# Adding the squares of a norm in pairs of tiles on GpSimd ahead of the sum on TensorE

## The chip, the cores and the metric

One Trainium2 chip, all 8 cores. Each core runs the same program on its own share: one prompt sequence of 2048 tokens, and 16 of the 128 sample sequences with 8 tokens each (128 tokens). There is no exchange between cores. The metric is the device time of the slowest core in microseconds (us).

## What is computed

One layer of a hybrid decoder, for a prompt group and a sample group with the same weights, and a final norm. Cut to what matters here:

```python
def rmsnorm(x, g):
    var = mean(x * x, axis=-1)                  # over 1024 channels
    return x * rsqrt(var + 1e-6) * g

x = x + 0.5 * swiglu(rmsnorm(x, g1))            # w_gate, w_up 1024x2816, w_down 2816x1024
h = rmsnorm(x, g2)                              # mixer: w_in 1024x1536, conv + scan, pooling
x = x + concat(y_lru, y_pool) @ w_out
x = x + cross_attend(rmsnorm(x, g3), mk, mv)    # 4 heads over 256 memory tokens
x = x + 0.5 * swiglu(rmsnorm(x, g4))
y = rmsnorm(x, g5)
```

So every token passes five norms of x, and the 256 memory tokens one norm of their own.

## The kernel before

**Layout.** x lies transposed in SBUF: channels on the 128 partitions in 8 tiles, tokens along the free axis. The tokens are cut into five blocks: A0, A1, B0, B1 with 512 prompt tokens each and S with the 128 sample tokens. A norm of one block squares the 8 tiles of x into a bf16 buffer `sq` (8 tiles of 512, or 128 for S; the buffers are hM or yM, hS for the sample block), on ScalarE (`square_a`, L533) or VectorE (`square_v`, L763), whichever is free. TensorE then multiplies the constant matrix `onesm` (all 1/1024) with each of the 8 tiles and accumulates them in one PSUM bank (`norm_sum`, L333 to L338, recorded at L307, where the helper `group` issues every matmul). The bank then holds the mean square of each token on every partition. ScalarE makes Ln (L540) and Exp (L542) of it, which gives 1/sqrt, and VectorE multiplies x with gain and that factor (`norm_apply`, L773), two tiles per step.

There are 25 such norms, five for each block: F1 (ahead of the first feed-forward part), M (mixer), X (cross attention), F2 (second feed-forward part) and Z (final). A norm's name is kind and block: F1A0, XB1, ZS. The memory norm (`mem_sum`) has a function of its own.

**Work and its order.** The feed-forward parts run in four phases: first part for A (A0, A1, S), first part for B, second part for A, second part for B with S. Beside them run "side" strands: block after block the mixer and cross attention (A0 and A1 during the second phase, B0, B1 and S during the third). Matmuls of the feed-forward part fill TensorE whenever no side work is ready, in groups of 8 (gate, up) or 7 to 8 (down) matmuls, each group into one of 8 PSUM banks.

Weights come as slabs of 128x2048 (f32 in HBM, 512 KB as bf16 in SBUF) into 8 slab buffers (`load`, L1014 to L1019). GpSimd issues these loads, since they cast; before the change this is nearly all that GpSimd does. A load waits on GpSimd for the last matmul that used the buffer. Three streams of loads (feed-forward, side, sample) share GpSimd's queue, with 4, 3 and 2 slabs in flight at most.

**The planner.** The order on every engine is made when the kernel is built. All work is written as generators ("strands", in `walk`) that yield what they need: an engine, events, PSUM banks, a slab. `Conductor.choose` runs a cost model (`Meter`): each engine has a clock, each event a time, and the next step is the one that can start first, with ties (within 0.15 us on TensorE, 0.05 us elsewhere) broken by rank. The order so found is then fixed, and each engine issues its steps in it, waiting on semaphores in that order. So where a step takes longer on the chip than the model says, its engine's queue stands still behind it. In the model a wait costs 0.12 us, a load 0.55 us on GpSimd, and `vector` n elements at 0.96 GHz with 146 cycles of overhead.

The strands of the norm: `squares` (L1454 ff.) asks for each tile's square as soon as its x tile is there and notes in `at_last` the last square on each engine; `summed` (L1472 ff.) asks for TensorE when those are done, and then for ScalarE; `products` asks for VectorE four times. After a norm in the middle of a block, x tiles come from the evictions of 8 output groups (`wout_x`, `wo_x`, `down_x`), so the squares follow these one by one.

Of the kernel before, what the change touches and what calls it, by code (L numbers as in the profile page):

```python
# [7 lines left out]
BF16 = mybir.dt.bfloat16  # L8
AF = mybir.ActivationFunctionType
ALU = mybir.AluOpType  # L10
# [5 lines left out]
WIDTH = {"A0": 512, "A1": 512, "B0": 512, "B1": 512, "S": 128}  # L16
# [5 lines left out]
WINS = (2, 4, 8, 16)  # L22
HC, HP = 3, 15
NSLAB = 8
SLAB = 2048

PE, ACT, DVE, POOL, SP = "PE", "ACT", "DVE", "POOL", "SP"
# [24 lines left out]
def allocate(nc, es):  # L52
    C = Chip()

    def din(name, shape):
        return nc.dram_tensor(name, shape, F32, kind="ExternalInput").ap()
# [6 lines left out]
    C.hist_d = din("hist", [128, 1216])  # L63
    C.ck_d = din("ck", [16, 128, SLAB])
    C.cv_d = din("cv", [16, 128, SLAB])
    C.W = {}
    for nm, n in (("f1gu", 22), ("f1d", 12), ("win", 6), ("wout", 4), ("wq", 4), ("wk", 4), ("wv", 4), ("wo", 4), ("f2gu", 22), ("f2d", 12)):
        C.W[nm] = din(nm, [n, 128, SLAB])
    C.gains_d = din("gains", [128, 48])
# [9 lines left out]
    def sb(name, shape, dtype=F32):  # L79
        return es.enter_context(nc.sbuf_tensor(name, shape, dtype))  # L80
# [6 lines left out]
    C.R = sb("R", [128, 7872])  # L87
    C.slabs = [sb(f"slab{i}", [128, SLAB], BF16) for i in range(NSLAB)]
    C.kT = sb("kT", [128, 8, 256], BF16)
# [40 lines left out]
    def rs(off, n):  # L130
# [24 lines left out]
    sems = ["full%d" % b for b in range(8)] + ["free%d" % b for b in range(8)]  # L155
    sems += ["w%d" % i for i in range(NSLAB)]
    sems += ["const", "bd", "xp0", "xp1", "xp2", "xp3", "xinA1", "xinS", "xinB0", "xinB1", "memin", "histin", "kout", "vout0", "vout1", "vout2", "vout3",
             "yout", "stout", "sout", "zero", "prep", "lamx", "lam", "sqa", "sqd", "ln", "rs", "h", "tanh", "hist", "cv", "cvb", "keep", "psum", "dl",
             "decay", "tb", "clip", "mult", "scan", "state", "y", "max", "pn", "kb", "kst", "part"]
    C.S = {n: es.enter_context(nc.semaphore("s_" + n)) for n in sems}  # L160
    return C
# [6 lines left out]
class Program:  # L168
# [34 lines left out]
    def norm_sum(self, nid, b, sq, slot, squared): pass  # L203
# [69 lines left out]
    def turned_s(self, ai, g, slot): pass  # L273
    def wo_x(self, b, d, slot): pass
    def setup_p(self): pass
    def load(self, slab, key, src, n, after): pass
    def pool_consts(self): pass
    def setup_s(self): pass
# [11 lines left out]
class TensorProgram(Program):  # L290
# [42 lines left out]
    def norm_sum(self, nid, b, sq, slot, squared):  # L333
        C, W = self.C, WIDTH[b]
        for k in squared:
            self.pe.wait_ge(*self.ev(*k))
        ps = self.room(slot)
        self.group(ps[:, 0:W], [(C.onesm[:], sq[:, c, 0:W]) for c in range(8)]).then_inc(*self.filled(slot, "sum", nid))  # L338

    def mem_sum(self, slot):  # L340
        C = self.C
# [664 lines left out]
class PoolProgram(Program):  # L1006
    def setup_p(self):
# [2 lines left out]
        e.wait_ge(*self.ev("ident0"))  # L1010
        e.affine_select(C.ident_f[:], C.ident_f[:], [[-1, 128]], ALU.not_equal, 1.0, base=0, channel_multiplier=1).then_inc(*self.up("zero", "ident"))

    def load(self, slab, key, src, n, after):
        i, k = slab  # L1014
        for a in after:
            self.pool.wait_ge(*self.ev(*a))
        if k:
            self.pool.wait_ge(*self.ev("slabend", i, k - 1))
        self.pool.dma_start(out=self.C.slabs[i][:, 0:n], in_=src[:, 0:n]).then_inc(*self.dma("w%d" % i, "slab", key))  # L1019
# [102 lines left out]
class Meter:  # L1122
# [26 lines left out]
        return self.vector(out, not isinstance(s, float))  # L1149

    def tensor_tensor(self, out, a, b, op):
        return self.vector(out)

    def tensor_scalar(self, out, a, s1, s2, *ops):
        return self.vector(out, not isinstance(s1, float), True)
# [50 lines left out]
def need(eng, *keys, banks=None, slab=False, hold=(), rank=None):  # L1206
    return Need(eng, keys, banks, slab, hold, rank)
# [19 lines left out]
class Conductor:  # L1227
# [5 lines left out]
    def __init__(self, T, order, board=None, meters=None):  # L1233
        self.T, self.order, self.board, self.meters = T, order, board, meters
        self.bank_n, self.bank_kind = [0] * 8, [""] * 8
        self.slab_n = [0] * NSLAB
        self.strands = []
# [50 lines left out]
    def choose(self):  # L1288
        banks = [self.bank_free(b) for b in range(8)]
        slabs = [self.slab_free(i) for i in range(NSLAB)]  # L1290
        first = {}
# [70 lines left out]
def walk(E, C, K):  # L1362
# [3 lines left out]
    rs = {"A0": Buffer([]), "A1": Buffer([]), "S": Buffer([])}  # L1366
# [77 lines left out]
    def ffn_loads():  # L1444
        out = []
        for F in ORDER:
            for t, (f0, nf) in enumerate(THIRDS):
                out += [((F, "gu", f0 + fl), C.W[F[0] + "gu"][f0 + fl], SLAB) for fl in range(nf)]
                out += [((F, "d", t, dp), C.W[F[0] + "d"][4 * t + dp], 2 * nf * 128) for dp in range(4)]
# [4 lines left out]
    def squares(nid, b, sq, keys, buf=None, fr=()):  # L1454
        fr, waited = list(fr), {}
        for c in range(8):
            g = yield need((ACT, DVE), *keys[c], hold=[buf] if buf is not None and c == 0 else ())
            if buf is not None and c == 0:
                fr = g.fr
            k = fr if g.eng not in waited else []  # L1460
            if waited.get(g.eng) != keys[c]:
                k = k + keys[c]
            waited[g.eng] = keys[c]
            if g.eng == ACT:
                E.square_a(nid, b, c, sq, k)
            else:
                E.square_v(nid, b, c, sq, k)
            at_last[nid, g.eng] = ("sq", nid, c)

    at_last = {}  # L1470

    def summed(nid, b, sq, kind="side"):  # L1472
        squared = [at_last[nid, x] for x in (ACT, DVE) if (nid, x) in at_last]
        g = yield need(PE, *squared, banks=(kind, 1))
        slot = g.slots[0]
        E.norm_sum(nid, b, sq, slot, squared)
        g = yield need(ACT, ("sum", nid), hold=[rs[b]])
        lo, hi = RCOL[b]
        E.norm_rstd(nid, C.rstd[:, lo:hi], hi - lo, slot, g.fr)
# [132 lines left out]
    def block(b, F, rank):  # L1612

        nid = "M" + b
        yield from squares(nid, b, C.hM8, xs(F, 2, b), hM)
        yield from summed(nid, b, C.hM8)
        yield from products(nid, 1, b, lambda c: C.hM8[:, c, :], [("sum", nid)])
        rfr = None
# [31 lines left out]
        yM.give(0, ("wout", b, 7))  # L1650
        nid = "X" + b
        yield from squares(nid, b, C.hM8, xs("mx", b), hM)
        yield from summed(nid, b, C.hM8)
        yield from products(nid, 2, b, lambda c: C.hM8[:, c, :], [("sum", nid)])
        for d in range(8):
# [28 lines left out]
        yM.give(0, ("wofull", b, 7))  # L1684
        nid = nid_of("f2", b)
        yield from squares(nid, b, C.hM8, xs("xa", b), hM)
        yield from summed(nid, b, C.hM8)
        hM.give(0, ("sum", nid))
        yield from products(nid, 4, b, to_hF(b), hF_free(("f2", b[0]), b))
# [43 lines left out]
    def side_loads(blocks):  # L1733
        out = []
        for b in blocks:
            out += [((b, "win", j), C.W["win"][j], SLAB) for j in (4, 5, 0, 1, 2, 3)]
            out += [((b, nm, j), C.W[nm][j], SLAB) for nm in ("wout", "wq", "wo") for j in range(4)]
# [223 lines left out]
def plan(C, T):  # L1961

    board = Board()
    meters = {kind: Meter(kind, board) for kind in (PE, ACT, DVE, POOL, SP)}
    order = []
    T.restart()
    walk(Estimate(C, T, **meters), C, Conductor(T, order, board, meters))
    return order, board, meters


def build_nc():
    nc = bass.Bass("TRN2", target_bir_lowering=False, dynamic_dma_scratch_size=4096)
    with contextlib.ExitStack() as es:
        C = allocate(nc, es)
        T = Tally()
        order, board, meters = plan(C, T)

        def program(kind, engine, e):
            T.restart()
            walk(kind(C, T, **{engine: e}), C, Conductor(T, order))  # L1980

        block = es.enter_context(nc.Block())
        block.tensor(lambda e: program(TensorProgram, PE, e))
        block.scalar(lambda e: program(ScalarProgram, ACT, e))
        block.vector(lambda e: program(VectorProgram, DVE, e))
        block.gpsimd(lambda e: program(PoolProgram, POOL, e))
        block.sync(lambda e: program(SyncProgram, SP, e))
    return nc
# [101 lines left out]
```

## Time and profile before

| | |
|---|---|
| median of 3 runs | 1426.83 us (1426.32 to 1429.49) |
| profiled execution, own time | 1427.61 us |
| its span, slowest core (core 0) | 1426.1 us |
| spans of the eight cores | 1408.3 to 1426.1 us |
| TensorE busy | 1363.3 us (96%), 7756 matmuls |
| VectorE / ScalarE / GpSimd busy | 824.7 / 501.4 / 143.3 us |
| mean granted TensorE clock, core 0 | 0.994 of full speed |

The span goes from the first to the last instruction of the slowest core, the execution's own time is 1.5 us longer, and the median of the runs lies 0.8 us under that execution. Busy time is the union of an engine's instructions. A single matmul's duration in the rows (379 ns for 512 columns) holds its passage through the array and overlaps the next one; the pitch of a series is read from the starts of neighbouring groups. "Idle before, releaser" is what the engine waited for.

### The profile page before, as it was taken

To read this page: it belongs to the slowest core of one execution; us is meant where nothing else is said; L and a number is where in the kernel's file an instruction comes from. 1 tells how busy PE (TensorE), PEld (TensorE's weight loads), DVE (VectorE), ACT (ScalarE), POOL (GpSimd) and SP (SyncE) were. 2 spreads that over 40 slices of the span, in tenths; PEclk is the share of its full clock that TensorE was granted. 3 is DMA by queue.
4 is the path that set the end of the run, shared out by engine and by line. 5 is a ranking of instruction groups with operands and counts; after the bars stand their busy time and mean duration, and the time that the engine had idled before them with its cause. 6 is when DMAs were issued, how large, how long until landed. Compare 5 with 4: busy or idle time off the path is not lost.

```text
span 1426.1 us, 23944 instructions; the slowest of 8 cores (1408.3 to 1426.1 us)
## 1 busy us (share of the span) xinstructions
PE 1363.3 (96%) x7756; PEld 670.8 (47%) x7756; DVE 824.7 (58%) x1538; ACT 501.4 (35%) x939; POOL 143.3 (10%) x303
## 2 busy tenths in 40 slices
PE   3979999998999999999999999999999999999996
PEld 1445555544445444454444444444444455555553
DVE  3634454486855677556778557576564774444446
ACT  3411140125534256254438343174254241011123
POOL 1010100001010010101011110111111100000000
PEclk9999999999999999999999999999999999999998
DMA  9479734308555474656487895987989894333303
GB/s 213 94 155 218 134 54 76 66 14 144 94 103 90 74 119 82 104 91 112 85 141 129 129 171 100 162 135 117 158 143 178 146 214 78 64 67 65 66 12 133
DMA packets 44327, 161.61 MB, mean 113 GB/s; under 512 B 5296, under 2 KB 7344, under 8 KB 42672
## 3 DMA queue, kind: packets, MB, share of 16 engines
q0 software_dynamic: 38448, 137.77, 57.6%
q1 hardware_dynamic: 5760, 22.30, 4.7%
q8 instruction: 68, 1.11, 0.3%
q14 instruction: 51, 0.42, 0.1%
HBM read 286.14 MB, written 11.67 MB: 209 GB/s over the span
## 4 chain that ended last, share of the span: by engine, by line
PE 86%; DMA 10%; issue 1%; DVE 1%; ACT 1%; POOL 0%; SPq 0%; DVEq 0%; ACTq 0%; POOLq 0%
PE psb L307 82%; PE psb L426 3%; DMA slab<-win 2%; DMA slab<-wo 2%; DMA slab<-cv 1%; DMA slab<-wk 1%; DMA slab<-wq 1%; DMA slab<-wout 1%; DMA xT<-x 1%; DMA slab<-ck 1%; DVE hF L773 1%; PE psb L458 1%; DMA R<-mem 0%; DVE xT L773 0%; PE psb L492 0%
## 5 line engine op out<-in xcount | busy, mean ns | idle before, releaser
L307 PE MATMUL psb<-hF,slab 128*128 128x512 bf16 (+1 forms) x3520 | 666.8, 348 | 4.1 <-DVE hF L773 4.1
L307 PEld LDWEIGHTS psb<-hF,slab 128*128 128x128 bf16 x3520 | 313.9, 98 | 333.7 <-issue 13.1
L307 PE MATMUL psb<-a,slab 128*128 128x512 bf16 (+1 forms) x1760 | 330.8, 347 | 1.5 <-DVE a L748 1.5
L527 ACT ACTIVATE sgt<-psb 128x512 f32<-128x512 f32 (+1 forms) x220 | 116.8, 532 | 503.9 <-PE psb L307 492.1
L740 DVE SCALAR_TENSOR_TENSOR sgt<-sgt,psb 128x512 f32<-128x512 f32 (+1 forms) x220 | 133.0, 607 | 195.3 <-ACT sgt L527 194.9
L307 PEld LDWEIGHTS psb<-a,slab 128*128 128x128 bf16 x1760 | 157.0, 98 | 163.9 <-issue 2.8
L756 DVE SCALAR_TENSOR_TENSOR xT<-psb,xT 128x512 f32<-128x512 f32 (+1 forms) x240 | 143.1, 609 | 125.4 <-PE psb L307 124.5
L748 DVE TENSOR_TENSOR a<-sgt,psb 128x512 bf16<-128x512 f32 (+1 forms) x220 | 132.3, 607 | 68.0 <-PE psb L307 55.8
L307 PE MATMUL psb<-hM,slab 128*128 128x512 bf16 x640 | 143.7, 382 | 6.6 <-DMA slab<-win 3.5
L533 ACT ACTIVATE hM<-xT 128x512 bf16<-128x512 f32 (+1 forms) x118 | 67.4, 603 | 102.0 <-DVE xT L956 46.8
L307 PEld LDWEIGHTS psb<-hM,slab 128*128 128x128 bf16 x640 | 62.4, 98 | 83.7 <-issue 11.8
L307 PE MATMUL psb<-yM,slab 128*128 128x512 bf16 x256 | 57.2, 379 | 3.9 <-DMA slab<-wo 3.8
L426 PE MATMUL psb<-yM,slab 128*128 128x512 bf16 x256 | 56.9, 379 | 2.0 <-DMA slab<-wout 1.9
L773 DVE SCALAR_TENSOR_TENSOR hF<-xT,gains_s,rstd 128x512 bf16<-128x512 f32 (+1 forms) x80 | 48.8, 665 | 12.0 <-ACT rstd L542 9.0
L307 PE MATMUL psb<-hM,onesm 128*128 128x512 bf16 (+1 forms) x136 | 32.5, 384 | 19.1 <-ACT hM L533 19.0
L773 DVE SCALAR_TENSOR_TENSOR hM<-xT,gains_s,rstd 128x512 bf16<-128x512 f32 x64 | 44.7, 746 | 6.4 <-ACT rstd L542 6.3
L1019 POOL DMA_DIRECT2D slab<-f2gu x44 | 23.2, 528 | 236.4 <-PE psb L307 226.3
L1003 DVE TENSOR_TENSOR xT<-xT,psb 128x512 f32<-128x512 f32 (+1 forms) x40 | 24.1, 607 | 35.8 <-PE psb L307 35.7
L1019 POOL DMA_DIRECT2D slab<-f1gu x44 | 23.4, 535 | 207.6 <-PE psb L307 185.5
L956 DVE TENSOR_TENSOR xT<-xT,psb 128x512 f32<-128x512 f32 (+1 forms) x40 | 24.1, 607 | 33.7 <-PE psb L426 33.7
L307 PEld LDWEIGHTS psb<-yM,slab 128*128 128x128 bf16 x256 | 24.5, 98 | 35.5 <-issue 6.9
L964 DVE TENSOR_REDUCE nmx<-psb 128x2 f32<-128x512 f32 x40 | 25.6, 684 | 26.8 <-PE psb L307 25.4
(159 smaller groups left out, 957.2 us busy)
## 6 DMA issues: line engine op xcount, KB each, us to landing
slab<-f1gu POOLq DMA_DIRECT2D x44, 512.0 KB, 6.1
slab<-f2gu POOLq DMA_DIRECT2D x44, 512.0 KB, 6.9
slab<-win POOLq DMA_DIRECT2D x30, 512.0 KB, 6.7
slab<-wout POOLq DMA_DIRECT2D x20, 512.0 KB, 6.4
slab<-wq POOLq DMA_DIRECT2D x20, 512.0 KB, 6.4
slab<-wo POOLq DMA_DIRECT2D x20, 512.0 KB, 7.1
slab<-ck POOLq DMA_DIRECT2D x16, 512.0 KB, 8.9
slab<-cv POOLq DMA_DIRECT2D x16, 512.0 KB, 8.3
```

The costliest lines, as they stand in the source:

```text
L307: ins = self.pe.matmul(out, l, r, start=(i == 0), stop=(i == len(pairs) - 1))
L426: ins = self.pe.matmul(ps[:, 0:W], v[:, k, (d % 2) * 128:(d % 2) * 128 + 128], y[:, k, 0:W], start=(i == 0), stop=(i == 7))
L527: e.activation(C.sgt[i][:, 0:W], C.psb[slot[0]][:, 0:W], AF.Tanh, scale=0.5).then_inc(*self.up("tanh", "t", F, t, fl, b))
L533: e.activation(sq[:, c, 0:W], C.X[b][:, c, :], AF.Square).then_inc(*self.up("sqa", "sq", nid, c))
L740: e.scalar_tensor_tensor(s, s, 1.0, C.psb[slot[0]][:, 0:W], ALU.add, ALU.mult).then_inc(*self.taken(slot, "s", F, t, fl, b))
L748: e.tensor_tensor(C.a[:, fl, f0:f0 + W], C.sgt[i][:, 0:W], C.psb[slot[0]][:, 0:W], ALU.mult).then_inc(*self.taken(slot, "a", F, t, fl, b))
L756: e.scalar_tensor_tensor(x, C.psb[slot[0]][:, 0:W], 0.25, x, ALU.mult, ALU.add).then_inc(*self.taken(slot, "x", F, t, b, d))
L773: ins = e.scalar_tensor_tensor(x if dst is None else dst(c), x, C.gains[:, gi, c:c + 1], rs, ALU.mult, ALU.mult)
L956: e.tensor_tensor(x, x, C.psb[slot[0]][:, 0:W], ALU.add).then_inc(*self.taken(slot, "x", "mx", b, d))
L964: ins = e.reduce_max(C.nmx[k][:, 2 * i:2 * i + 2], C.psb[slots[i][0]][:, :].rearrange("p (a m) -> p a m", a=2), axis=AX.X, negate=True)
L1003: e.tensor_tensor(x, x, C.psb[slot[0]][:, 0:W], ALU.add).then_inc(*self.taken(slot, "x", "xa", b, d))
L1019: self.pool.dma_start(out=self.C.slabs[i][:, 0:n], in_=src[:, 0:n]).then_inc(*self.dma("w%d" % i, "slab", key))
```

## The change

For each norm except F1A0, ZB1 and ZS, GpSimd adds tiles of squares in pairs: after the squares of tiles 0 to 3 it adds tiles 2 and 3 onto 0 and 1 in one instruction of 128x1024 elements (2x512; 2x128 for S), and after tiles 4 to 7 it adds tiles 6 and 7 onto 4 and 5. The sum on TensorE waits for both and takes the four tiles 0, 1, 4, 5. The three norms named keep eight matmuls and no pair. The memory norm is as before. The planner's cost model gets a price for the pair (0.0027 us per element and 0.1 us), and a price for a VectorE `tensor_tensor` with two bf16 inputs.

```diff
+WHOLE = ("F1A0", "ZB1", "ZS")
...
     def norm_sum(self, nid, b, sq, slot, squared):
...
-        self.group(ps[:, 0:W], [(C.onesm[:], sq[:, c, 0:W]) for c in range(8)]).then_inc(*self.filled(slot, "sum", nid))
+        tiles = range(8) if nid in WHOLE else (0, 1, 4, 5)
+        self.group(ps[:, 0:W], [(C.onesm[:], sq[:, c, 0:W]) for c in tiles]).then_inc(*self.filled(slot, "sum", nid))
...
 class PoolProgram(Program):
+    def pair(self, nid, b, sq, half, keys):
+
+        C, e, W = self.C, self.pool, WIDTH[b]
+        for k in keys:
+            e.wait_ge(*self.ev(*k))
+        lo = 4 * half
+        e.tensor_tensor(sq[:, lo:lo + 2, 0:W], sq[:, lo:lo + 2, 0:W], sq[:, lo + 2:lo + 4, 0:W], ALU.add).then_inc(*self.up("pair", "pair", nid, half))
...
 class Meter:
     def tensor_tensor(self, out, a, b, op):
-        return self.vector(out)
+        if self.kind == POOL:
+            return self.spend(out.free_size() * 0.0027 + 0.1)
+        return self.vector(out, half=(a.dtype == BF16 and b.dtype == BF16))
...
     def squares(nid, b, sq, keys, buf=None, fr=()):
...
             at_last[nid, g.eng] = ("sq", nid, c)
+            if c % 4 == 3 and nid not in WHOLE:
+                K.begin(paired(nid, b, sq, c // 4, [at_last[nid, x] for x in (ACT, DVE) if (nid, x) in at_last]), PAIR_RANK)
...
+    PAIR_RANK = (1,)
+
+    def paired(nid, b, sq, half, squared):
+        yield need(POOL, *squared)
+        E.pair(nid, b, sq, half, squared)
+
     def summed(nid, b, sq, kind="side"):
-        squared = [at_last[nid, x] for x in (ACT, DVE) if (nid, x) in at_last]
+        if nid in WHOLE:
+            squared = [at_last[nid, x] for x in (ACT, DVE) if (nid, x) in at_last]
+        else:
+            squared = [("pair", nid, 0), ("pair", nid, 1)]
```

## Rows read from the trace of the kernel before

**Rows 1.** The page: span, and busy time, share and count by engine.
```profile
span 1426.1 us, 23944 instructions; the slowest of 8 cores (1408.3 to 1426.1 us)
PE 1363.3 (96%) x7756; PEld 670.8 (47%) x7756; DVE 824.7 (58%) x1538; ACT 501.4 (35%) x939; POOL 143.3 (10%) x303
```
**Rows 2.** TensorE's own waits: waited for, total us, times, longest us.
```profile
PE psb L307 <- DMA slab<-wk: 8.7, 2, 6.2
...
PE psb L307 <- DMA slab<-wo: 3.8, 4, 1.9
PE psb L307 <- DMA slab<-win: 3.5, 2, 3.1
```
**Rows 3.** The sums' matmuls by shape: count, busy us, mean ns, idle before.
```profile
L307 PE MATMUL psb<-hM,onesm 128*128 128x512 bf16 x128 | 31.9, 394 | 17.8 <-ACT hM L533 17.7
...
L307 PE MATMUL psb<-yM,onesm 128*128 128x512 bf16 x32 | 7.6, 379 | 0.0
...
L307 PE MATMUL psb<-hS,onesm 128*128 128x128 bf16 x32 | 2.4, 219 | 0.0
```
**Rows 4.** Timeline of TensorE: start us, length us, work; a wide and an S sum.
```profile
34.22 0.61 PE L307 MATMUL psb<-hS,onesm 128*128 128x128 bf16 x8
34.66 18.77 PE L307 MATMUL psb<-hF,slab 128*128 128x512 bf16 x104
...
199.23 1.89 PE L307 MATMUL psb<-hM,onesm 128*128 128x512 bf16 x8
200.96 6.24 PE L307 MATMUL psb<-hF,slab 128*128 128x128 bf16 x40
```
**Rows 5.** GpSimd's groups, smallest ones: shapes, count, busy us, mean ns.
```profile
L1028 POOL MEMSET invc<- 128x1 f32 x26 | 1.1, 98 | 0.5
...
L1011 POOL TENSOR_SCALAR_AFFINE_SELECT ident_f<-ident_f 128x128 f32<-128x128 f32 x1 | 0.3, 287 | 0.2 <-POOL ident_f L1009 0.2
```
**Rows 6.** VectorE's groups with two inputs in SBUF: squares and products.
```profile
L773 DVE SCALAR_TENSOR_TENSOR hM<-xT,gains_s,rstd 128x512 bf16<-128x512 f32 x64 | 44.7, 746 | 6.4 <-ACT rstd L542 6.3
...
L763 DVE TENSOR_TENSOR hM<-xT 128x512 bf16<-128x512 f32 x18 | 11.5, 687 | 20.2 <-DMA xT<-x 11.0 <-PE psb L307 9.1
```
**Rows 7.** Timelines of ScalarE and TensorE at norm XA1: last square, sum, what follows.
```profile
589.84 0.63 ACT L533 ACTIVATE hM<-xT 128x512 bf16<-128x512 f32 x1 [1.10 <-DVE xT L956]
...
591.80 1.89 PE L307 MATMUL psb<-hM,onesm 128*128 128x512 bf16 x8
...
607.56 0.81 PE L307 MATMUL psb<-hM,slab 128*128 128x512 bf16 x3
```
**Rows 8.** Timeline of GpSimd in that stretch; DMA issues: KB, us to landing.
```profile
585.66 0.53 POOL L1019 DMA_DIRECT2D slab<-wq  x1 [6.54 <-issue]
...
591.00 0.53 POOL L1019 DMA_DIRECT2D slab<-f1gu  x1 [0.97 <-PE psb L307]
...
slab<-f1gu POOLq DMA_DIRECT2D x44, 512.0 KB, 6.1
```
**Rows 9.** The stages with the tightest loads: PE, PEld, DVE, ACT, POOL busy, clock, DMA share, GB/s.
```profile
850.00:950.00 100.00, 96.35 (x534) 44.75 (x531) 67.15 (x127) 38.85 (x76) 12.67 (x24) 1.00 0.78 133
950.00:1100.00 150.00, 145.06 (x849) 68.29 (x850) 85.24 (x154) 68.89 (x137) 22.97 (x44) 1.00 0.88 148
```
**Rows 10.** Timelines at the end: ScalarE's last square of ZB0, its sum, VectorE's products.
```profile
1396.58 0.63 ACT L533 ACTIVATE hM<-xT 128x512 bf16<-128x512 f32 x1 [0.88 <-DVE xT L756]
...
1398.48 1.89 PE L307 MATMUL psb<-hM,onesm 128*128 128x512 bf16 x8
...
1404.42 1.41 DVE L773 SCALAR_TENSOR_TENSOR xT<-xT,gains_s,rstd 128x512 f32<-128x512 f32 x2
...
1415.02 7.48 DVE L773 SCALAR_TENSOR_TENSOR xT<-xT,gains_s,rstd 128x512 f32<-128x512 f32 x16
```
**Rows 11.** Timeline of VectorE around norm MB0: products for hF between evictions.
```profile
713.33 1.41 DVE L773 SCALAR_TENSOR_TENSOR hF<-xT,gains_s,rstd 128x512 bf16<-128x512 f32 x2
714.65 0.68 DVE L756 SCALAR_TENSOR_TENSOR xT<-psb,xT 128x512 f32<-128x512 f32 x1
```

More of the change, by code:

```diff
@@ L157, in allocate @@
     sems += ["const", "bd", "xp0", "xp1", "xp2", "xp3", "xinA1", "xinS", "xinB0", "xinB1", "memin", "histin", "kout", "vout0", "vout1", "vout2", "vout3",
-             "yout", "stout", "sout", "zero", "prep", "lamx", "lam", "sqa", "sqd", "ln", "rs", "h", "tanh", "hist", "cv", "cvb", "keep", "psum", "dl",
+             "yout", "stout", "sout", "zero", "prep", "lamx", "lam", "sqa", "sqd", "pair", "ln", "rs", "h", "tanh", "hist", "cv", "cvb", "keep", "psum", "dl",
              "decay", "tb", "clip", "mult", "scan", "state", "y", "max", "pn", "kb", "kst", "part"]
@@ L275, in setup_p, with pair @@
     def setup_p(self): pass
+    def pair(self, nid, b, sq, half, keys): pass
     def load(self, slab, key, src, n, after): pass
```

## The prediction

> **What bounds the kernel now.** The page comes first: TensorE is busy for 1363.3 of 1426.1 us, VectorE for 824.7, GpSimd for 143.3 [rows 1]. So TensorE sets the time, and a microsecond of matmuls taken away is worth up to a microsecond, if nothing else steps into its place. Its own waits come next: the greatest single one lies at the start, ahead of norm F1A0, and the rest goes mostly to weight slabs on their way: 8.7 + 3.8 + 3.5 = 16.0 us for three kinds of slab [rows 2]. No sum in the middle of the run has waited for its squares: all 17.7 us of idle time of the sums' largest group fall on the first one, the two others have 0.0 [rows 3]. The feed-forward work fills TensorE while a norm's chain runs beside it. Last I read the places where a norm meets its successor, on ScalarE, TensorE and GpSimd [rows 4, 7, 8, 10, 11].
>
> **What is removed.** The sums are 128 + 32 matmuls of 512 columns and 32 + 8 of 128 columns: 20 wide norms and 5 of block S [rows 3]. F1A0 and ZB1 stay whole among the wide ones, ZS among those of S. So 18 wide norms lose four matmuls each and 4 narrow ones lose four each. A wide sum of eight takes from 199.23 to 200.96, 1.73 us, so four less are 0.865 us. A narrow one takes from 34.22 to 34.66, 0.44 us, so four less are 0.22 us [rows 4]. Saved: 18 x 0.865 + 4 x 0.22 = 16.45 us of TensorE, at full clock. The weight loads that go with them lie under the matmuls [rows 1] and count nothing more.
>
> **What is added.** 36 additions of 128x1024 bf16 and 8 of 128x256 on GpSimd. The trace has no GpSimd operation with two inputs in SBUF. The nearest is the affine select: 287 ns for 128 elements, against 98 ns for a memset of one [rows 5], so (287 - 98) / 128 = 1.48 ns for an element read once. For 1024 elements this gives 0.1 + 1.5 = 1.6 us with one input, and 3.1 us if the second is read after the first. Bounds: VectorE adds 512 in 0.687 us [rows 6], so 1.2 us from below, and the affine select's 287 ns eight times, with both inputs read in turn, 4.6 us from above. I take 2.4 us, between one reading and two of the row that is nearest (same engine, SBUF to SBUF). GpSimd then gains 36 x 2.4 + 8 x 0.7 = 92 us and stands at 235 of 1426 us: no bound in the sum, only in its order. By the Trainium skill, GPSIMD Engine Reference, section 3.1, a two-input add of 2048 f32 elements takes 4497 ns; half of it, an estimate, is 2.25 us, and the sum would come out the same.
>
> **The chain of a norm gets longer.** Half 0 is added while the later tiles are still evicted and is hidden. Half 1 starts after the last square: semaphore, 2.4 us, semaphore, then a sum that is 0.865 us shorter. So Ln starts some 1.8 us later. Is TensorE then idle? In XA1 the last square ends at 590.47 and the sum starts at 591.80; the first matmul on its result is at 607.56, and down and gate groups fill the time between [rows 7]. The planner knows of the pair and prices it at 1024 x 0.0027 + 0.1 = 2.86 us, so it places the sum after another group or two of main work. With 2.4 us on the chip the pair is done earlier than planned, and the cover of now (1.33 us from square to sum in XA1, 1.27 in ZB0 [rows 7, 10], of which some 0.25 is the semaphore) is kept. Cost: 0.3 us over all norms. If the cover is gone, the price is the slower rival below.
>
> **GpSimd's queue.** Behind the waiting pair stand the loads. Around XA1 they are at 585.66 and 591.00 [rows 8]. Half 1 would stand between 590.7 and 593.1, so the load of 591.00 goes up to 2.1 us later. It is a gate slab, with four slabs of its stream in flight, each of 16 matmuls for each of two blocks (6.9 us at 0.216 us each), so some 14 us of cover are left against a landing after 6.1 us [rows 8]. The wq slabs were issued earlier and are used from 607.56 [rows 7]. Where loads are tight (850 to 1100 us, TensorE idle for 3.65 + 4.94 = 8.6 us, DMA share 0.78 and 0.88 [rows 9]) four wide sums shorten the time under which a load hides. I give back a third of their 3.5 us there: 1.1 us. SP's queue is not touched.
>
> **VectorE.** Its products and its own squares read two operands from SBUF (0.75 and 0.69 us [rows 6]). Around MB0 products for hF go in twos of 1.41 us between evictions, exactly when half 1 of MB0 would run [rows 11]. No row shows the two engines at once. From below a meeting costs nothing. From above each of the 36 wide pairs holds VectorE for its whole 2.4 us, 86 us on an engine with 600 us of idle time, of which TensorE sees what its five main banks (8.6 us of groups) don't cover. I take 0.1 us for each wide norm, nearer to nothing since few products fall into that window: 1.8 us.
>
> **The end.** ZB0's products start at 1404.42, the last products at 1415.02, and VectorE is nearly full between [rows 10]. With Ln 1.8 us later, VectorE has less to do in the middle and the same at the end: 1.7 us lost. ZB1 and ZS keep their short chain. **The start**: F1A1 has its sum between groups of F1A0's block; nothing is lost or won beyond the matmuls. The new VectorE price in the planner meets no instruction there, since its `tensor_tensor`s have an f32 or PSUM operand, so it costs nothing, and there is no work that has to cover it.
>
> **Sum.** 16.45 - 0.3 - 1.1 - 1.8 - 1.7 = 11.5 us. From the profiled execution's own 1427.6 us this gives 1416.1; the median of the runs is 0.8 us lower, so I predict **1415.3 us**.
>
> **The rivals.**
> - *All of it comes through* (0.15). No give-back, or the new order has fewer slab waits: 1426.8 - 16.5 = 1410.3, down to 1407 if a fifth of the 16.0 us of slab waits goes too. For it: sums never wait now [rows 3]. Against it: the tail [rows 10].
> - *VectorE is held* (0.17 with the next). By the Trainium skill, SBUF — State Buffer, practical consequences, a VectorE instruction with two SBUF inputs contends with a GpSimd instruction that reads SBUF, and the second fully blocks. As a mechanism here: products and squares stand still for up to 2.4 us, evictions queue behind them, and a wide norm costs TensorE 0.4 us rather than 0.1: 5.4 us more, 1420.7. For it: MB0's window [rows 11]; MA0's looks the same. Against it: 42% of VectorE's time is idle [rows 1].
> - *Loads late*: the pair pushes tight side and sample slabs. If eight of the 22 norms hit a tight slab and lose the pair's 2.1 us after its cover of 1 us, that is 8 x 1.1 = 9 us: 1424.
> - *Slower: the pair is longer than its slot* (0.15). The order on TensorE is fixed by 2.86 us. Cover beyond the semaphore is about 1.0 us in the rows. If a pair takes 4.6 us, plus 0.75 us behind a VectorE product, it overruns the plan by 2.5 us, and the sum stands at the head of TensorE's queue for 1.5 us in each of 22 norms: 33 us, less 16.5 saved, 1443. It decides from 16.5 / 22 = 0.75 us of wait per norm, that is from an overrun of 1.75 us or a pair of 4.6 us with nothing else given back, and of 4.4 us with my other terms.
> - *The sums were free anyway* (no change, in the 0.09 below): holds only where TensorE waits right behind a sum, which no row shows in the middle of the run.
>
> **How the numbers follow.** My case (1412 to 1419) has 0.44; all of it 0.15; VectorE or loads partly eating it, still faster than 1424, 0.17; within 0.2% (1424.0 to 1429.7, about what a measurement of this kernel can tell from no change) 0.09; slower 0.15. Faster is 0.44 + 0.15 + 0.17 = 0.76. The range starts at 1408, leaving 0.03 below. Upwards it takes in the partial cases and most of "no change", to 1428, with some 0.16 above it for the slower rival, whose 1443 it doesn't reach.
>
> **What would show it.** In the changed profile: 7756 - 72 - 16 = 7668 matmuls and TensorE busy near 1347 us; 88 onesm matmuls fewer; GpSimd additions of 2 to 3 us, GpSimd busy near 235 us; no wait of TensorE for GpSimd above some tenths; slab waits of TensorE as before within 3 us; Ln about 1.8 us later after the last square. Wrong would be: TensorE waiting for the pair in many norms (pair too long), VectorE instructions of 2 to 3 us in the products (held), or slab waits that grow by 5 us and more (the queue).

## The result, and the profile after

The change makes the kernel faster by 0.24%: ratio 0.9976 (95% interval 0.9968 to 0.9985), 1425.92 us against 1429.49 us, medians of 23 runs each. That is 3.4 us. I had predicted 1415.3 us, 11.5 us less, in a range of 1408 to 1428. The median lies in that range and the sign is right, but the gain is less than a third of the one forecast. (All ratios here are of undisturbed runs; in the others one half of the chip has a lower clock, whatever the kernel.)

The slowest core of the profiled execution is core 2. Its page begins:

```profile
span 1423.1 us, 23743 instructions; the slowest of 8 cores (1407.1 to 1423.1 us)
PE 1342.0 (94%) x7522; PEld 665.5 (47%) x7668; DVE 840.2 (59%) x1531; ACT 503.8 (35%) x946; POOL 228.9 (16%) x347
```

Against [rows 1] (there core 0 was the slowest): weight loads on TensorE fall from 7756 to 7668, the 88 that were to go (146 matmul records are missing from this trace, so its matmul count and busy time are a little low). GpSimd is at 228.9 us; VectorE rose by 15.5 us. So the work is gone, and the time is not. TensorE's own waits show where it stayed (waited for, total us, times, longest us):

```profile
PE psb L309 <- ACT hM L536: 18.8, 2, 17.5
PE psb L309 <- ACT R L551: 9.7, 1, 9.7
PE psb L309 <- DMA slab<-wo: 8.2, 3, 4.4
PE psb L309 <- DMA slab<-wk: 8.1, 2, 6.4
PE psb L309 <- DVE hF L776: 6.4, 4, 3.2
PE psb L309 <- DMA slab<-win: 3.9, 4, 2.8
```

One line had no place in [rows 2]: 9.7 us for ScalarE's squares of the memory tokens (L551), in a single wait. In the kernel before, on the same core, the same wait is 1.6 us long (on the eight cores it is 0 to 2.0 us before, and 6.9 to 9.9 us after):

```profile
PE psb L307 <- ACT R L548: 1.6, 1, 1.6
```

And no line has GpSimd in it: on this core the additions are on time for every sum (on core 4 TensorE waits for one, 0.2 us). The rows of ScalarE say why the memory squares are late. Before, and then after (start, length, work, and idle time before it with its releaser):

```profile
51.64 2.56 ACT L548 ACTIVATE R<-R 128x256 bf16<-128x256 f32 x8 [4.08 <-DMA R<-mem]
```
```profile
59.24 2.58 ACT L551 ACTIVATE R<-R 128x256 bf16<-128x256 f32 x8 [13.99 <-DMA R<-mem]
```

ScalarE waits for the transfer of the memory tokens. The DMA issues (count, KB, us from issue to landing) of the two kernels on this core:

```profile
R<-mem SPq DMA_DIRECT2D x1, 1024.0 KB, 6.9
```
```profile
R<-mem SPq DMA_DIRECT2D x1, 1024.0 KB, 12.8
```

The transfer is issued 1.6 us later (46.32 against 44.69) and itself takes 5.9 us longer. GpSimd's timeline shows what shares the DMA engines with it. Before (core 2), then after:

```profile
16.34 2.11 POOL L1019 DMA_DIRECT2D slab<-f1gu  x4 [13.68 <-DMA xT<-x]
18.41 0.56 POOL L1023 DMA_DIRECT2D bd_s<-bd  x1
...
21.09 1.59 POOL L1019 DMA_DIRECT2D slab<-f1gu  x3 [0.25 <-issue]
49.49 0.53 POOL L1019 DMA_DIRECT2D slab<-f1d  x1 [26.81 <-PE psb L307]
```
```profile
16.52 1.59 POOL L1030 DMA_DIRECT2D slab<-f1gu  x3 [13.84 <-DMA xT<-x]
25.23 2.12 POOL L1022 TENSOR_TENSOR yM<-yM 128x1024 bf16<-128x1024 bf16 x1 [7.12 <-ACT yM L536]
31.23 2.64 POOL L1022 TENSOR_TENSOR yM<-yM 128x1024 bf16<-128x1024 bf16 x1 [3.89 <-DVE yM L766]
33.84 1.28 POOL L1022 TENSOR_TENSOR hS<-hS 128x256 bf16<-128x256 bf16 x2
35.07 0.57 POOL L1030 DMA_DIRECT2D slab<-f1gu  x1
...
38.67 1.59 POOL L1030 DMA_DIRECT2D slab<-f1gu  x3 [0.34 <-issue]
```

Eight slabs of gate and up weights are loaded at the start. Before, all are issued by 22.7 us, with only short constants between them. After, the last four stand behind the pairs of F1A1 and F1S, which wait for squares, and are issued at 35.1 to 40.3 us. The DMA engines were half free in between (share 0.45 at 30 to 40 us, below), and still run the four slabs when the memory input is issued (46.3 us), so it shares the engines with them: the last of the four lands 19.3 us after its issue, at about 59 us, when the memory tokens land too. Before, the last slab had landed by about 47 us (25.3 us after its issue), 3 us after the memory input was issued. The windows of TensorE, before (core 2) and after, show the damage (columns as in [rows 9]; the last three are granted clock, DMA share, GB/s):

```profile
30.00:40.00 10.00, 9.95 (x49) 4.67 (x49) 4.68 (x7) 6.44 (x10) 0.00 (x0) 0.92 1.05 170
50.00:60.00 10.00, 8.35 (x65) 5.01 (x64) 4.22 (x12) 7.54 (x17) 0.02 (x1) 1.00 0.31 56
60.00:70.00 10.00, 9.95 (x62) 5.11 (x61) 6.07 (x14) 1.77 (x5) 0.00 (x0) 1.00 0.01 2
```
```profile
30.00:40.00 10.00, 9.97 (x35) 4.01 (x36) 4.64 (x10) 3.30 (x4) 7.74 (x38) 0.75 0.45 68
50.00:60.00 10.00, 2.42 (x23) 1.47 (x21) 1.87 (x4) 0.76 (x3) 0.53 (x1) 0.77 0.98 214
60.00:70.00 10.00, 7.79 (x44) 4.30 (x46) 5.13 (x11) 6.68 (x14) 0.00 (x0) 0.71 0.01 3
```

DMA share 0.45 where it was 1.05, then 0.98 where it was 0.31. TensorE starts 21 matmuls in the window at 50 us instead of 64 (its weight loads, the complete count), and its clock is down from 1.00 to 0.77 and 0.71, that is for part of these windows at 1.2 instead of 2.4 GHz: it had stood idle for 9.7 us, from 52.5 to 62.2 us. The wait is charged twice, once as idle time and once as slow matmuls after it. All eight cores show it: 0.71 to 0.84 at 50 to 60 us and 0.71 to 0.93 at 60 to 70 us, where before one core had 0.83 in the first of these windows and all others 1.00.

### The profile page after: what moved, and what is told of

Same layout as the page of the kernel before. It is cut to its first block, busy times and chain, and to the rows that moved or that the text cites. A ratio compares the mean times of both kernels' runs of the same rounds, so it can differ in the third digit from the quotient of the medians.

```text
span 1423.1 us, 23743 instructions; the slowest of 8 cores (1407.1 to 1423.1 us)
## 1 busy us (share of the span) xinstructions
PE 1342.0 (94%) x7522; PEld 665.5 (47%) x7668; DVE 840.2 (59%) x1531; ACT 503.8 (35%) x946; POOL 228.9 (16%) x347
## 4 chain that ended last, share of the span: by engine, by line
PE 87%; DMA 8%; issue 2%; DVE 2%; ACT 1%; POOL 0%; SPq 0%; DVEq 0%; ACTq 0%; POOLq 0%
PE psb L309 82%; PE psb L429 4%; DMA slab<-wo 2%; DMA slab<-win 2%; DMA slab<-wk 1%; DMA slab<-wq 1%; DMA R<-mem 1%; DMA xT<-x 1%; DVE hF L776 1%; PE psb L461 1%; DVE xT L776 1%; DMA slab<-wout 0%; DVE xT L759 0%; PE psb L481 0%; PE psb L495 0%
## 5 line engine op out<-in xcount | busy, mean ns | idle before, releaser
L751 DVE TENSOR_TENSOR a<-sgt,psb 128x512 bf16<-128x512 f32 (+1 forms) x220 | 132.4, 606 | 59.8 <-PE psb L309 47.3
L1022 POOL TENSOR_TENSOR hM<-hM 128x1024 bf16<-128x1024 bf16 x30 | 65.5, 2187 | 112.5 <-ACT hM L536 108.0
L776 DVE SCALAR_TENSOR_TENSOR hF<-xT,gains_s,rstd 128x512 bf16<-128x512 f32 (+1 forms) x80 | 56.9, 767 | 8.2 <-ACT rstd L545 8.2
```

What stands on the lines that cost most here:

```text
L751: e.tensor_tensor(C.a[:, fl, f0:f0 + W], C.sgt[i][:, 0:W], C.psb[slot[0]][:, 0:W], ALU.mult).then_inc(*self.taken(slot, "a", F, t, fl, b))
L776: ins = e.scalar_tensor_tensor(x if dst is None else dst(c), x, C.gains[:, gi, c:c + 1], rs, ALU.mult, ALU.mult)
L1022: e.tensor_tensor(sq[:, lo:lo + 2, 0:W], sq[:, lo:lo + 2, 0:W], sq[:, lo + 2:lo + 4, 0:W], ALU.add).then_inc(*self.up("pair", "pair", nid, ...
```

## The experiments

All ratios are against the kernel before, run beside each on the same chip; each kernel ran 4 to 13 times. The chip was not the same one for all of them, so kernels are compared with each other by their ratios, and by medians only where they ran together. The diffs are against the changed kernel, except for the two that start from the kernel before.

**Is it the start?** The first pair of runs takes the two early norms out, or leaves them alone in.

```diff
-WHOLE = ("F1A0", "ZB1", "ZS")
+WHOLE = ("F1A0", "F1A1", "F1S", "ZB1", "ZS")
```

> The changed kernel, but the two norms that run during the start, F1A1 and F1S, keep eight matmuls and have no pair; 20 norms are paired. The changed kernel gained 0.24% (3.4 us) where 16.45 us of matmuls went. Theory, start: some 10 us are lost before 100 us, because the pairs of F1A1 and F1S stand in GpSimd's queue ahead of weight loads. Then this kernel saves 15.4 us of matmuls, loses some 3 us elsewhere, and comes out 12 to 13 us under the kernel before, ratio 0.991, with the wait for the memory squares back from 9.7 to about 1.7 us. Rival, spread: each norm loses about 0.6 us through longer chains and held engines; then it comes out 3 to 4 us under, ratio 0.9975.

Measured: 0.9887 (0.9872 to 0.9902), 16.2 us under the kernel before and, by the ratios, 0.89% or 12.7 us under the changed one. TensorE's wait for the memory squares is back:

```profile
PE psb L309 <- ACT R L551: 1.1, 1, 1.1
```

The start theory holds, and the other 20 norms give back next to nothing (their matmuls are 15.4 us).

```diff
-WHOLE = ("F1A0", "ZB1", "ZS")
+WHOLE = tuple(f + b for f in ("F1", "M", "X", "F2", "Z") for b in ("A0", "A1", "B0", "B1", "S") if f + b not in ("F1A1", "F1S"))
```

> Only F1A1 and F1S are paired; the 23 others keep eight matmuls. Saves 1.1 us of matmuls. Theory, start: the 10 us are all here, so it is 8 to 10 us slower than the kernel before, ratio 1.006 to 1.007. Rival, spread: two norms' share, so no change within 0.1%.

Measured: 1.0101 (1.0043 to 1.0158). Slower as expected, with a wide interval that holds the 8 to 10 us; the wait for the memory squares is 9.2 us. Three of the four runs behind this ratio (1438.8, 1440.6 and 1441.8 us) lie 8 to 11 us above the kernel before (1430.9 us); the fourth, 1459.8 us, lifts the ratio. So two norms whose matmuls save 1.1 us cost about as much as the whole change was to bring.

**Is a saved matmul worth its time?** Two runs with only the cost or only the saving.

```diff
-        tiles = range(8) if nid in WHOLE else (0, 1, 4, 5)
+        tiles = range(8)
```

> All pairs of the changed kernel, but every sum takes all eight tiles again, so tiles 2, 3, 6, 7 are counted twice in the mean square; nothing else is changed. It holds the whole cost of the pairs without the saving. If the matmuls saved are worth their full 16.45 us, the costs are 13 us and this is 13 us slower than the kernel before, ratio 1.009. Rival, that the saved matmuls were covered by other waits and worth little: then this is as fast as the changed kernel, ratio 0.998 to 1.000.

Measured: 1.0061 (1.0045 to 1.0076), 8.7 us slower, less than the 13 us expected, yet far from the rival's 0.998 to 1.000. The difference to the changed kernel is 0.85%, 12 us for the 16.45 us of matmuls.

```diff
-            if c % 4 == 3 and nid not in WHOLE:
+            if False:
...
-        if nid in WHOLE:
-            squared = [at_last[nid, x] for x in (ACT, DVE) if (nid, x) in at_last]
-        else:
-            squared = [("pair", nid, 0), ("pair", nid, 1)]
+        squared = [at_last[nid, x] for x in (ACT, DVE) if (nid, x) in at_last]
```

> No pairs, and the sums of the 22 norms take tiles 0, 1, 4, 5 alone, so half of the squares are left out of the mean. It holds the whole saving without the cost. If the matmuls are worth their full time: 16 us faster than the kernel before, ratio 0.989. Rival, that they were covered: 3 to 5 us faster, ratio 0.997.

Measured: 0.9933 (0.9911 to 0.9955), between the two. It should have been the fastest of all, and the kernel with 20 norms paired is faster. No single wait makes up the difference. TensorE stands idle for 15.0 us between 400 and 1000 us (mean of the eight cores) where it is 8.4 us in the kernel with 20 norms paired and 9.6 us in the kernel before; on every core 2.8 us of it is a single wait for a hidden tile of the feed-forward part (`a`, L751), which the kernel with 20 norms paired does not have there, and the waits for wout slabs are longer too. The work is the same or less, so this lies in the order; see the chance of the order below.

**Which part of the start: late loads or a held VectorE?** In the changed kernel a product of F1A0 also took some 2 us longer, right beside the first addition. Four products take 4.59 us in VectorE's timeline, where each has 0.75 us in [rows 6], and TensorE waits for the second pair of them:

```profile
25.29 4.59 DVE L776 SCALAR_TENSOR_TENSOR hF<-xT,gains_s,rstd 128x512 bf16<-128x512 f32 x4
```
```profile
28.70 1.01 PE L309 MATMUL psb<-hF,slab 128*128 128x512 bf16 x2 [2.17 <-DVE hF L776]
```

```diff
-            keys = [] if i < depth else [("spent", loads[i - depth][0])]
+            keys = [] if i < (8 if depth == 4 else depth) else [("spent", loads[i - depth][0])]
```

> All pairs of the changed kernel; the planner may issue the first eight slabs of the feed-forward stream at once (a depth of 8 instead of 4 for these), so that they stand in GpSimd's queue ahead of the pairs of F1A1 and F1S. In the changed kernel four of them came behind those pairs, at 35 to 40 us. Theory, queue: the late loads are what pushes the memory input (landed at 59 us instead of 52), so the wait for the memory squares falls from 9.7 to 3 us or less and the kernel gains 6 to 8 us on the changed one, ratio 0.992 to 0.993. Rival, hold: what costs is that the pair holds VectorE's products at 25 to 30 us and TensorE's clock stays low longer; then it gains 2 us or less, ratio 0.996 to 0.998.

Measured: 0.9895 (0.9878 to 0.9912), 1414.35 us: 15 us under the kernel before and 11.6 us under the changed one, more than expected. All 44 additions are still there, and the product is still held (the same 2.17 us wait). The seven loads now come first:

```profile
16.01 3.70 POOL L1030 DMA_DIRECT2D slab<-f1gu  x7 [13.34 <-DMA xT<-x]
24.26 2.58 POOL L1022 TENSOR_TENSOR yM<-yM 128x1024 bf16<-128x1024 bf16 x1 [4.54 <-ACT yM L536]
```

TensorE does not wait for the memory squares at all, and the window at 50 us stands at 9.95 us busy and clock 1.00. The memory input lands after 6.3 us instead of 12.8. In the first 400 us TensorE is idle for 33.9 us (mean of the eight cores), where it was 33.0 in the kernel before and 43.2 in the changed one. So the queue is the cause and the hold a small part.

```diff
     def paired(nid, b, sq, half, squared):
+        squared = squared + ([("h", "F1A0", 3)] if nid in ("F1A1", "F1S") else [])
```

This goes on top of the loads-first edit.

> As the kernel with the loads first, and in addition the pairs of F1A1 and F1S wait until the products of F1A0 are done, so that no addition on GpSimd stands beside them. Theory: the product that took 2.2 us longer takes 0.75 us again, TensorE's wait at 28.7 us is gone and its clock is full some microseconds earlier; 2 to 4 us faster than the kernel with the loads first. If holding VectorE costs nothing, the two are equal.

Measured: 0.9884 (0.9870 to 0.9898), median 1411.92, the lowest of all, 2.4 us under the one before it by the medians, 1.6 by the ratios; the intervals overlap, so the times alone do not tell the two apart. Its profile shows the step: the wait is 0.31 us again and the first sum of F1A1 starts 2.9 us earlier (34.60 against 37.53).

```profile
26.31 1.01 PE L309 MATMUL psb<-hF,slab 128*128 128x512 bf16 x2 [0.31 <-DVE hF L776]
```

**Is it the longer chain?** The next kernel keeps chain and pairs, and moves them off GpSimd.

```diff
-class PoolProgram(Program):
+class VectorProgram(Program):
...
     def pair(self, nid, b, sq, half, keys):
-        C, e, W = self.C, self.pool, WIDTH[b]
+        C, e, W = self.C, self.dve, WIDTH[b]
...
-        yield need(POOL, *squared)
+        yield need(DVE, *squared)
```

> The same 44 additions for the same 22 norms, all issued by VectorE instead of GpSimd. Two bf16 inputs: the row should show 0.6 to 0.8 us for 1024 elements if VectorE runs them at two per cycle, 1.2 us if not. GpSimd's queue then holds loads alone, so the start is as in the kernel before and the gain is the 16.45 us less up to 3 us of VectorE time in the tail: 1414 to 1417, ratio 0.989 to 0.991. If a longer chain of the norm were the cost, and not GpSimd's queue, it would be as slow as the changed kernel, ratio 0.998.

Measured: 0.9909 (0.9891 to 0.9927). VectorE adds 1024 bf16 elements in the time that it needs for a square of 512 f32 elements (687 ns, [rows 6]), less than a third of GpSimd's time:

```profile
L774 DVE TENSOR_TENSOR hM<-hM 128x1024 bf16<-128x1024 bf16 x30 | 20.4, 683 | 2.1 <-ACT hM L536 2.0
```

Both early norms are paired in it and nothing is lost at the start: the memory input lands after 7.2 us, and TensorE is busy throughout from 50 to 60 us. It was GpSimd's queue, not the pair. Three different cures (no pair there, loads first, pairs on VectorE) give 0.9887, 0.9895 and 0.9909.

**Does the planner's generous price matter?**

```diff
-WHOLE = ("F1A0", "ZB1", "ZS")
+WHOLE = ("F1A0", "F1A1", "F1S", "ZB1", "ZS")
...
-            return self.spend(out.free_size() * 0.0027 + 0.1)
+            return self.spend(out.free_size() * 0.0020 + 0.1)
```

> As the kernel with F1A1 and F1S whole, but the planner's price for a pair is 0.0020 us per element (2.15 us for 1024, the 2.19 us that the chip showed) instead of 0.0027 (2.86 us). Theory, chance of the order: costs of the pair are small, and the time differs from that kernel's only by the chance of another order, by up to 0.3% either way. Rival, cover: the surplus in the price keeps TensorE from waiting, so with the true price it waits for GpSimd by 0.3 us and more in each norm and is 5 us slower.

Measured: 0.9905 (0.9889 to 0.9921), the same as with the higher price (0.9887) within the intervals. But TensorE now does wait for GpSimd:

```profile
PE psb L309 <- POOL hM L1022: 1.6, 2, 1.0
```

On the eight cores it is 1.4 to 1.8 us in two or three waits, where the kernel with the higher price has one such wait, 0.2 us, on one core of eight. The rival, 0.3 us and more in each norm and 5 us in all, falls; what is left of it is that the surplus in the price hides some 1.5 us.

**What is chance of the order, and what is the depth?** Both edits are on the kernel before.

```diff
-        self.until = max(self.until, self.board.time(sem.name, value) + 0.12)
+        self.until = max(self.until, self.board.time(sem.name, value) + 0.16)
```

> The kernel before, with 0.16 us instead of 0.12 us for a wait in the planner's cost model: the same work, in another order. It measures what chance of the order is worth. If the order hardly matters, within 0.1% of the kernel before. If the two surprising results (only two norms paired: ratio 1.010; no pairs: 0.993) hold such chance, this one lies off by 0.3% or more.

Measured: 0.9979 (0.9962 to 0.9995). The same work in another order is worth 3 us (0.7 to 5.4 by the interval), nearly the gain of the whole change. That lies between the two outcomes expected (within 0.1%, or 0.3% and more). So differences of about 0.2% between kernels with different orders mean nothing for a mechanism. This holds for the result as well: that the changed kernel is 0.24% faster is measured, but no more than another order alone can give. The 11.6 us between it and the kernel with the loads first are well above that.

```diff
-            keys = [] if i < depth else [("spent", loads[i - depth][0])]
+            keys = [] if i < (8 if depth == 4 else depth) else [("spent", loads[i - depth][0])]
```

> The kernel before, without pairs, with the first eight slabs at once in the plan. In its queue they already stand there with nothing before them but constants. Theory: no gain, ratio 0.998 to 1.002, and the gain of the same edit on the changed kernel is that the loads left the pairs' shadow. Rival: the planner's new depth is itself a better plan; then this kernel gains 5 us or more, ratio below 0.9965.

Measured: 0.9999 (0.9985 to 1.0013). Without pairs the edit does nothing. Its 11.6 us on the changed kernel are damage undone.

**The balance without the queue's damage.** Loads first, all pairs, and eight tiles in every sum:

```diff
-        tiles = range(8) if nid in WHOLE else (0, 1, 4, 5)
+        tiles = range(8)
```

> As the kernel with the loads first, all pairs, but each sum takes all eight tiles, so tiles 2, 3, 6, 7 are counted twice in the mean square. It holds the pairs' cost without the queue's damage and without the saving. Theory: the 16.45 us come back nearly whole, 13 to 16 us slower than the kernel with the loads first, ratio 0.9985 to 1.001 against the kernel before. Rival: the saved matmuls are half covered by slab waits; then ratio 0.995.

Measured: 1.0006 (0.9993 to 1.0019). With the loads first, 44 additions on GpSimd cost 0.06%, 0.9 us, not told from nothing, nor from the 0.2% of another order. Against the 0.9895 with four tiles the matmuls are worth 1.11%, 15.9 us, of the 16.45 reckoned (the two intervals leave some 3 us either way).

**The tail.** On top of the kernel with loads first and late pairs:

```diff
-WHOLE = ("F1A0", "ZB1", "ZS")
+WHOLE = ("F1A0", "ZB0", "ZB1", "ZS")
```

> As the kernel with the loads first and the late pairs of F1A1 and F1S, and in addition ZB0, the last paired norm, keeps eight matmuls. My prediction gave 1.7 us to a longer chain in the tail. If that is right, 0.8 us faster (0.87 us of matmuls more, 1.7 us of tail less); if VectorE's work in the tail is as long either way, 0.9 us slower. Both near the noise, so the profile decides: ZB0's Ln should come earlier after its last square, and the stretch from that square to the end of the span shorter by up to 1.7 us.

Measured: 0.9890 (0.9864 to 0.9917), not told from the 0.9884 without it. The profile tells more. ZB0's last square and the start of its Ln, with the pair (loads first, late pairs) and then without:

```profile
1380.33 0.63 ACT L536 ACTIVATE hM<-xT 128x512 bf16<-128x512 f32 x1 [0.88 <-DVE xT L759]
...
1388.31 0.69 ACT L543 ACTIVATE rstd<-psb,epsc 128x512 f32<-128x512 f32 x1
```
```profile
1378.98 0.63 ACT L536 ACTIVATE hM<-xT 128x512 bf16<-128x512 f32 x1 [0.88 <-DVE xT L759]
...
1384.19 0.69 ACT L543 ACTIVATE rstd<-psb,epsc 128x512 f32<-128x512 f32 x1
```

From the square's end Ln comes after 7.35 us with the pair and 4.58 without. The last products of the two kernels end the work of VectorE:

```profile
1397.90 8.80 DVE L776 SCALAR_TENSOR_TENSOR xT<-xT,gains_s,rstd 128x512 f32<-128x512 f32 x18
```
```profile
1397.41 7.48 DVE L776 SCALAR_TENSOR_TENSOR xT<-xT,gains_s,rstd 128x512 f32<-128x512 f32 x16
```

From the square's end to theirs it is 25.74 us with the pair (1380.96 to 1406.70) and 25.28 us without (1379.61 to 1404.89). All eight cores show the same within 0.01 us, and the kernel before has the 25.28 and 4.59 us too. So the pair lengthens the tail by 0.46 us although it takes 0.87 us of matmuls from it: ZB0's pair brings less than nothing.

## Why the prediction was wrong

**What bounds the kernel**: right. Matmuls taken away were worth 15.9 of 16.45 us, within some 3 us, once the queue was mended.

**The step that failed** is in "The end. The start", as the prediction put it: "F1A1 has its sum between groups of F1A0's block; nothing is lost or won beyond the matmuls", and with it the paragraph on GpSimd's queue, which followed the queue around XA1 and in the tight stretch, and not at the start. There the pairs stand ahead of four loads. These loads have no wait of their own: the planner had set them late, at the time it thought a slab would be spent, but only short constants stood before them in the queue of the kernel before, so the chip issued them early, without the plan saying so. The waiting pairs in front of them take that away: they are issued some 17 us later (the first of the four at 35.1 against 17.9 us, the last of the row at 16.34; the next at 38.7 against 21.1). The price is the 9.7 us wait (1.6 before) and the slow clock around it. The sum put this at nothing; it measured 11.6 us (loads first), or 12.7 us (those two norms whole). The forecast 11.5 us less those 11.6 us would be no gain at all. That 3.4 us were left is because the other four terms were set too high: with the loads first the kernel gains 15.0 us, so together they took 1.4 of the 16.45 us, where the sum had 4.9. The rival "loads late" had the right mechanism in the wrong place: it looked at eight tight side slabs in the middle with 1.1 us each, and it was four loads of the main stream at the start.

**The pair's own time**: 2.4 us taken, 2.19 measured (0.67 for the narrow ones, 0.7 taken), so the slower rival, whose point was 4.4 to 4.6 us, was far off. (The bound from below, 1.2 us, was taken from VectorE's f32 squares; VectorE adds the bf16 tiles in 0.683 us, so it was no bound. The sum did not use it.) By the Trainium skill, GPSIMD Engine Reference, section 3.1, an add of 2048 f32 elements takes 4497 ns; half of it, an estimate, is 2.25 us, and the trace agrees:

```profile
L1022 POOL TENSOR_TENSOR hM<-hM 128x1024 bf16<-128x1024 bf16 x30 | 65.5, 2187 | 112.5 <-ACT hM L536 108.0 <-DVE hM L766 4.4
```

**The chain**: 0.3 us taken, and TensorE waits for GpSimd on one core only, 0.2 us. The size is right, and so is the reason given, the planner's surplus: without it the wait is 1.4 to 1.8 us. But Ln comes later than the 1.8 us forecast: in the tail, where it can be read, 7.35 instead of 4.59 us after the last square, so 2.8 us.

**VectorE held**: 1.8 us taken. The holds are real: VectorE is busy for 15.5 us more, 0.43 us for each of the 36 wide pairs, where the bound from above was 2.4 us. These are the rows of after that answer to [rows 6] (count, busy us, mean ns):

```profile
L776 DVE SCALAR_TENSOR_TENSOR hF<-xT,gains_s,rstd 128x512 bf16<-128x512 f32 x64 | 52.5, 872 | 8.0 <-ACT rstd L545 8.0
...
L766 DVE TENSOR_TENSOR hM<-xT 128x512 bf16<-128x512 f32 x18 | 14.8, 864 | 20.1 <-DMA xT<-x 10.6 <-PE psb L309 9.4
```

The products for hF take 872 ns in the mean instead of 745, the squares on VectorE 864 instead of 687, and one square takes 2614 ns. VectorE's 15.5 us more are nearly all such waiting. By the Trainium skill, SBUF — State Buffer, section "SBUF: two separate sides", a VectorE instruction with two SBUF inputs and a GpSimd instruction that reads SBUF exclude each other for the whole instruction; the single rows of 2.6 us (0.69 plus nearly one addition) agree. TensorE saw it at the start, 1.9 us (2.17 instead of 0.31), worth 1.6 to 2.4 us there, which the intervals do not tell from nothing. No other wait of TensorE for a held product stands out; the rest lay in idle time. As a price to the kernel the term was about right, as was the judgement that idle time covers it.

**Loads in the tight stretch**: 1.1 us taken, nothing found. Between 850 and 1100 us TensorE is idle for 6.9 us before (mean of the eight cores), 4.5 us after and 5.3 us with the loads first.

**The tail**: 1.7 us taken, 0.46 + 0.87 = 1.3 us measured, if the 0.87 us of matmuls would otherwise have shortened it in full.

What stays open: these single sizes add up to more than the 1.4 us that the loads-first kernel gave back, by less than the 3 us that another order is worth. And the kernel with four tiles and no pairs (0.9933) should be at least as fast as those at 0.9887 to 0.9895. Its loss lies in idle time of TensorE in the middle, but why its order is worse there is not known. Another order of the same work is worth 0.2% in the one case tried; whether such chance reaches the 0.4 to 0.5% of this kernel was not tried.

## What to carry to other kernels

In a queue that issues in order, a step that waits is a barrier for all behind it (here for four loads, by 17 us), also for those that ran ahead of the plan unseen; before one is added, read from the trace when each step of that queue ran, against when it was meant to, above all at the start. Follow the queue over the whole span: an engine that is 10% busy can still be the one whose order sets the time. And where a plan is made by a greedy planner, run the same work in another order once, to know what a difference of 0.2% is worth.

## What was not expected of the hardware

The long wait cost TensorE more than its idle time: around and behind the 9.7 us the granted clock was 0.77 and 0.71 (50 to 70 us) where it had been 1.00, and the eight matmuls of the memory sum right behind it took 1.86 us instead of 1.03. The short waits of the first 40 us show no such rule: with the same held product, five cores of the changed kernel have 0.75 to 0.81 at 30 to 40 us and three have 1.00; in the kernel before three have 0.92 to 0.99 and five 1.00. And for these additions VectorE is not only faster (0.683 against 2.187 us for 1024 bf16 elements); on GpSimd the same additions cost VectorE 15.5 us of its own time in holds, so that they relieved it by little: the 36 wide ones would have taken 36 x 0.683 = 24.6 us there, and VectorE's busy time is 840.2 us with the additions on GpSimd and 846.7 us with them on VectorE.
